# A decoder trunk on one core: GpSimd's chunk of the wide convolution starts with the first gates, VectorE's share moves, the short convolution's products move one chunk kind later

**Profiler page.** One profiled execution on the slowest core, in us unless ns is written; L12 is line 12 of the kernel. 1 busy time (PEld: TensorE's weight loads), 2 busy tenths in 40 slices (PEclk: granted clock), 3 DMA queues, 4 the chain that ended last, 5 costly groups with the idle time before them and its releaser, 6 DMA issues.

```text
span 2048.0 us, 38853 instructions
## 1 busy us (share of the span) xinstructions
PE 2012.5 (98%) x16572; PEld 1971.4 (96%) x16572; DVE 1231.0 (60%) x1667; ACT 781.3 (38%) x1209; POOL 380.1 (19%) x238
## 2 busy tenths in 40 slices
PE   7999999999999999999999999999999999999998
PEld 7999999999999999999999989999989999999998
DVE  5998678755546543355559876787455555533445
ACT  5314433653533342233233235346444333322332
POOL 0794000211103000000309920002111120000003
PEclk9999999999999999999999999999999999999999
DMA  7222222222322222222432221232223222222223
GB/s 263 80 103 76 71 93 83 83 96 83 124 84 103 94 86 93 98 83 79 142 124 93 89 81 63 94 104 86 73 102 126 83 104 82 92 93 93 93 77 129
DMA packets 38290, 199.51 MB, mean 97 GB/s; under 512 B 9298, under 2 KB 10450, under 8 KB 19664
## 3 DMA queue, kind: packets, MB, share of 16 engines
q1 hardware_dynamic: 29376, 180.03, 25.0%
q10 hardware_dynamic: 8784, 17.57, 2.5%
HBM read 187.42 MB, written 12.29 MB: 98 GB/s over the span
## 4 chain that ended last, share of the span: by engine, by line
PE 85%; DVE 11%; ACT 2%; issue 1%; DMA 0%; POOL 0%; ACTq 0%; DVEq 0%; POOLq 0%
PE acc L606 80%; DVE cacc L1320 2%; DVE wlo L1326 2%; DVE q L1317 1%; ACT tmp L987 1%; PE m L707 1%; PE m L694 1%; DVE sct L1320 1%; DVE gt L1317 1%; PE m L720 1%; PE m L623 1%; PE m L822 0%; PE m L794 0%; PE m L832 0%; PE m L782 0%
## 5 line engine op out<-in xcount | busy, mean ns | idle before, releaser
L606 PE MATMUL acc<-xhi,wlo 128*128 128x260 f32 x3680 | 753.9, 286 | 12.2 <-DVE xlo L1307 9.9
L606 PE MATMUL acc<-xhi,whi 128*128 128x260 f32 x3680 | 742.8, 283 | 0.0
L606 PE MATMUL acc<-xlo,whi 128*128 128x260 f32 x3680 | 742.0, 283 | 0.0
L606 PEld LDWEIGHTS acc<-xhi,wlo 128*128 128x128 f32 x3680 | 570.8, 189 | 26.4 <-DVE wlo L1293 9.8
L606 PEld LDWEIGHTS acc<-xhi,whi 128*128 128x128 f32 x3680 | 568.9, 189 | 0.0
L606 PEld LDWEIGHTS acc<-xlo,whi 128*128 128x128 f32 x3680 | 568.6, 189 | 0.0
L1326 DVE TENSOR_TENSOR wlo<-raw,whi 128x1024 fp32r<-128x1024 f32 (+3 forms) x344 | 436.7, 1278 | 36.3 <-ACT whi L1004 34.9
L1004 ACT ACTIVATE whi<-raw 128x1024 fp32r<-128x1024 f32 (+3 forms) x344 | 331.9, 994 | 238.6 <-PE acc L606 189.4
L987 ACT ACTIVATE gt<-gt 128x520 f32<-128x520 f32 x226 | 144.3, 639 | 212.1 <-DVE gt L1317 207.2
L1317 DVE TENSOR_TENSOR gt<-acc,rstd 128x520 f32<-128x520 f32 x80 | 55.8, 698 | 198.2 <-PE acc L606 185.9
L606 PE MATMUL acc<-hhi,whi 128*128 128x260 f32 x704 | 141.6, 282 | 0.0
(11 more groups left out here) (224 smaller groups left out, 2172.6 us busy)
## 6 DMA issues: line engine op xcount, KB each, us to landing
raw<-in_wt SPq DMA_DIRECT2D x142, 1024.0 KB, 4.8
raw<-in_wt SPq DMA_DIRECT2D x16, 768.0 KB, 4.0
raw<-in_wt SPq DMA_DIRECT2D x16, 640.0 KB, 3.7
x<-yt ACTq DMA_DIRECT2D x2, 2080.0 KB, 9.3
yt<-x ACTq DMA_DIRECT2D x16, 260.0 KB, 2.0
x<-in_xt SPq DMA_DIRECT2D x4, 520.0 KB, 6.9
yt<-in_xt SPq DMA_DIRECT2D x1, 2080.0 KB, 16.9
s<-in_gs ACTq DMA_DIRECT2D x4, 512.0 KB, 3.7
```

What stands on the lines that cost most here:

```text
L606: ins = nc.tensor.matmul(out[:, h], a, b[:, h * TH:h * TH + TH], start=first and n == 0, stop=last and n == 2)
```

**Old kernel.**

| | before |
|---|---|
| median of three runs | 2051.53 us (2046.03 to 2051.7) |
| profiled execution, its time | 2049.75 us |
| profiled execution, its span | 2048.0 us |
| PE busy | 2012.5 us (98%) |
| DVE busy | 1231.0 us (60%) |
| POOL busy | 380.1 us (19%) |
| POOL's chunk of the wide convolution, layer 0 | starts at 61.7 us, last step starts at 175.4 us |
| DVE, six products of one short-convolution chunk, while POOL works | 123.28 to 127.46 us |
| the same for the last chunk, after POOL's last step | 177.68 to 180.16 us |
| POOL adds the chunks, layer 0 | starts at 351.9 us |

**Computes.**

```python
xn = rms_norm(x, norm_mix)
proj = xn @ w_in
(sc_h, sc_b, sc_c, cf_a, cf_b, aq, ak, av, gq, gk, gv, gg, ga, gates) = jnp.split(proj, IN_SPLIT_POINTS, axis=-1)
conv_u, new_sc = causal_dwconv(sc_buf, sc_c * sc_h, conv_short)               # 3 taps, 512 channels
o_a = sc_b * conv_u
c, new_cf = causal_dwconv(cf_buf, cf_a * jax.nn.sigmoid(cf_b), conv_conf, conv_conf_b)   # 31 taps, 512 channels
o_b = jax.nn.silu(layer_norm(c, conf_ln_g, conf_ln_b))
q = rope(rms_norm(aq...)); k = rope(rms_norm(ak...)); v = av
o_c, new_k, new_v = sliding_window_attention(q, k, v, ...)                     # 128-query blocks
...
merged = sum over r of sigmoid(gate_r) * (o_r @ w_branch[r])
x = x + merged @ w_out;  x = x + SwiGLU(rms_norm(x))
```

**Change tried.** POOL waits, before its chunk, until DVE has evacuated slot 25 (`acc_out` at S_GATE_A). DVE's 93 taps are spread anew: 53 instead of 40 before slot 26, one a slot in slots 26 to 39 and three a slot from 40 on, so that the last one falls in slot 48 instead of 53. The six products of the short convolution stand behind the evacuation of slot kind scb instead of scc. The attention groups 2 to 7 take other slots.

```diff
-ATT = [S_AV + n for n in (7, 9, 11, 13, 19, 21, 24, 28)]
+ATT = [S_AV + n for n in (7, 9, 12, 14, 17, 19, 22, 25)]
...
-for _first, _last, _m in ((4, 7, 3), (8, 9, 4), (10, 17, 2), (20, 21, 2), (29, 29, 2), (30, 33, 1), (34, 37, 2),
-                          (38, 41, 1), (42, 53, 3)):
+for _first, _last, _m in ((4, 5, 5), (6, 7, 4), (8, 9, 5), (10, 11, 4), (12, 15, 2), (16, 17, 1), (20, 20, 2),
+                          (21, 21, 1), (22, 22, 3), (23, 23, 1), (26, 38, 1), (39, 39, 1), (40, 53, 3)):
...
                             st.need(tt(scu[:, c, W1 - 1:W1 - 1 + SEQ], tmp[:, c % 2, 0:SEQ], y[:, 0:SEQ], ALU.mult,
                                        "sc_written"))
 
+                        elif kind == "scb":
+                            y = sct[:, c % 2]
+                            out_of(n, tmp[:, c % 2])
+                            st.need(("sc_written", c + 1))
                             w = [par_("cs", c * W1 + i) for i in range(W1)]
                             for i in range(W1):
                                 up, us = scu[:, c, i:i + SEQ], scs[:, i, c]
...
                                     stt(y[:, 0:SEQ], up, w[i], y[:, 0:SEQ], ALU.mult, ALU.add)
                                     stt(y[:, SEQ:T], us, w[i], y[:, SEQ:T], ALU.mult, ALU.add)
                             st.settled()
-                        elif kind == "scb":
-                            y = sct[:, c % 2]
-                            st.need(out_of(n, tmp[:, c % 2]))
+                            st.need(("acc_out", n + 1))
                             tt(y, y, tmp[:, c % 2], ALU.mult, "sc_o")
...
+                    g.wait_ge(s["acc_out"], at("acc_out", layer) + S_GATE_A)
                     g.wait_ge(s["cf_written"], at("cf_written", layer) + KB)
                     g.wait_ge(s["ss_mm"], at("ss_mm", layer) + 1)
```

**Estimate beforehand.** PE, busy for 98% of the span, was taken to set the time. About 18 us of waits and clock loss, less 6 for new waits, less 3 for interference, gave about 9 us gained: 2042 us, between 2031 and 2053.

**After the run.** About level: a run takes 0.18% less time than it did.

The changed kernel takes 2045.48 us, the median of 13 runs (2043.14 to 2046.41). The kernel before, run 13 times beside it, takes 2047.62 us. The ratio is 0.9982, with a 95% interval of 0.9975 to 0.999. So the gain is real and small: 0.0018 of 2047.6 is 3.7 us, where about 9 us had been forecast. The profiled execution took 2044.12 us, with a span of 2042.2 us where the trace of before has 2048.0.

A forecast was written before the change was run, and what follows sets the result against it.

The forecast's parts named there:

- the outcome that had been given 0.27: Whole kernel: time within 0.3% of the kernel before, chance 0.27, beside 0.62 for faster and 0.11 for slower.
- The wait for qz goes: Ahead of slot 16: products (4.2 us) and a tap leave, so PE's qz wait of 3.6 us a layer should go.
- The clock follows: Attention stretch: PE's clock of 0.97 and 0.93 costs about 1.5 and 3.5 us; most of this loss should go.
- New waits of 1 us at slot 19, 1.4 at slot 20 and 0.5 near slot 27: Products between scb evacuation and split, later sample softmax and copy: new PE waits of 3 us a layer.
- The wait for prob goes: Attention stretch: PE's prob wait of 1.6 to 2.3 us goes; 6.1 us in all counted within reach.
- GpSimd's interference in the first gates, 3 us allowed for both layers: Slots 26 to 45: POOL's interference moves where DVE idled a third of the time; mostly absorbed, 3 us allowed.
- The taps as a neutral move: Ahead of slot 26: 13 more taps, 9.7 us, mostly ahead of slot 12, where DVE has idle time.

The follow-up runs named there:

- run 13: Not a run's label: the text says the kernel before was run 13 times beside the changed kernel, and takes 2047.62 us.

**Why the prediction was right in direction and too high in its gain.**

**The main cause of the measured outcome.** GpSimd's late start alone takes the kernel from about 2048 to 2039.3 us, as its interference leaves the stretch in which DVE was saturated, and with it goes PE's wait for qz, the queries of the sample tokens (7.1 us over both layers). The other parts of the change give 6 us of that back: with them the kernel took 2045.5 us. Of the parts undone singly, the new spread of taps from slot 26 on gives back the most. With those taps alone put back, the changed kernel took 2037.5 us, 8.0 us less.

**The number.** The prediction said 2042 us, between 2031 and 2053, and gave 0.62 to a gain of over 0.3%. The measured 2045.5 us lies in the range, but the gain is 0.18%, the outcome that had been given 0.27. That the time missed by only 3.5 us is in part luck: the 9 us were taken off 2051.5 us, a median of three runs, and the median of 13 runs of the same kernel is 2047.6.

**The wait for qz goes: right, for the wrong part of the change.** The prediction let the 3.57 us a layer go because the products and a tap leave slot 16. They do go. But with the late start alone there was no qz wait either, and with the products put back in the changed kernel there was none. Without interference DVE's work ahead of qz is shorter (the six products take 2.5 instead of 4.2 us, and taps and splits shrink too), and that was enough.

**The clock follows: right where it was looked at.** The 50 us windows with 0.97 and 0.93 went to 1.00 once PE no longer stood for 3.57 us in them. But a wait of 2.8 us arose in the windows from 250 and from 1260 us, and their clock is 0.97; with the taps from slot 26 on put back and that wait at 1.66 us, both are at 1.00. The prediction counted the whole 5 us of clock as gained. Over the span the clock rose from 0.995 to 0.997, which by my estimate is 0.002 of 2048, about 4 us.

**New waits of 1 us at slot 19, 1.4 at slot 20 and 0.5 near slot 27: mis-sized.** The products now stand behind the evacuation of the scb slots, and this was to cost 3 us a layer. The changed kernel waits for 0 us at slot 19, 0.18 at slot 20 and 1.34 after slot 27, 1.5 us in all. The first two are smaller presumably because DVE had no arrears; no run isolates this. These errors would have made the kernel faster than forecast.

**The wait for prob goes: the term that failed.** PE waits for prob, the scaled attention probabilities of a group, before it transposes them. The prediction took all of these 6.1 us as within reach, and put only 0.5 us near slot 27 in their place. It counted the waits of 1.61 and 2.28 us after slot 24, which do go, and passed over the wait of 1.1 us a layer behind a group that has two short branch slots after its scores. The new attention slots give two groups that position, and their waits stand after slots 32 and 40. All waits for prob came to 10.4 us. With GpSimd's chunk cut to one tap, so that hardly anything interferes, these two still cost 1.05 us each, 4.2 us for both layers.

**GpSimd's interference in the first gates, 3 us allowed for both layers: the second half of the same failure.** Cutting GpSimd's chunk in the changed kernel took it from 2045.5 to 2037.2 us, so the interference costs 8.3 us. The step that misled was to reason from DVE's idle share, a third of that stretch. PE does not wait for DVE's sum of work there but for a chain of scores, maximum, exponentials and scaling, each released by the one before. In the chain behind the longest wait an instruction of four elements a partition took 1.24 instead of 0.17 us, as a GpSimd addition had begun 0.09 us ahead of it; with two smaller encounters later in the chain this made a wait of 1.05 us one of 2.83. Idle time elsewhere in the slot does not help a chain.

**The taps as a neutral move: wrong.** The prediction saw in the taps only 9.7 us of extra DVE work, mostly in idle time ahead of slot 12, and these cost little or nothing: with the taps ahead of slot 26 put back alone the time was 2043.6 us against 2045.5, and the intervals overlap. It did not look at the taps behind slot 26 at all. There the shift changed which of DVE's instructions meet one of GpSimd's: with those taps put back, the same two 128x4 instructions took 0.38 and 0.20 us instead of 1.24 and 0.52, and the wait after slot 40 shrank from 2.83 to 1.66 us.

**What stays open.** The parts do not add up. The new taps cost 10.3 us on top of the late start alone (2039.3 to 2049.6), and 15.9 us once the new attention slots are there too (2032.9 to 2048.8); with the products also moved they cost 6.2 us (2039.3 to 2045.5). The moved products cost 6.4 us with the old taps (2032.9 to 2039.3) and gain 3.3 us with the new ones (2048.8 to 2045.5), late start and new attention slots given. The waits for prob and the clock carry most of the differences, but not all: two kernels whose PE waits sum to the same 23.4 us and whose clocks are equal (0.999) differ by 2.1 us of span (2037.3 and 2035.2). For two groups, those that wait after slots 32 and 40, the slowed instructions add up to the difference of the waits wherever two kernels were compared instruction by instruction. Why the encounters fall better in one variant than in another is open.

**What to carry to other kernels.**

Work that slows a neighbouring engine belongs where the neighbour has neither saturation nor a short chain that the bounding engine waits for. A low busy share by itself is not slack: GpSimd's chunk cost 8.3 us in a stretch where DVE had been idle for a third of the time. When a change bundles a start time with a rebalancing of work and new slots, run each alone with the start time: here the bundle took 2045.5 us, the start time alone 2039.3, and start time with the new attention slots 2032.9. A chain between two matmuls should be given slots by the PE time that they really hold, as two slots of 24 matmuls are worth 5.9 us and two of 48 are worth twice that.

**What the runs showed of the hardware that was not expected.**

What GpSimd adds to a VectorE instruction does not scale with that instruction's size. It depends on which of GpSimd's two instructions is under way, its addition (two inputs in SBUF) or its scaling (one tensor), and on how much of it is left. In the changed kernel, in order of time:

```profile
196.09 1.27 POOL L1794 TENSOR_TENSOR cacc<-cacc,ssum 128x512 f32<-128x512 f32 x1
...
196.13 2.31 DVE L1326 TENSOR_TENSOR wlo<-raw,whi 128x1024 fp32r<-128x1024 f32 x1
...
256.77 1.57 POOL L1791 TENSOR_SCALAR ssum<-cfu,pr 128x512 f32<-128x512 f32 x1
...
257.52 0.74 DVE L1320 SCALAR_TENSOR_TENSOR cacc<-cfu,pr,cacc 128x512 f32<-128x512 f32 x1
258.18 1.22 DVE L1326 TENSOR_TENSOR wlo<-raw,whi 128x1024 fp32r<-128x1024 f32 x1
```

The wlo (the low part of a split weight tile) that began 0.04 us into an addition took 2.31 us instead of 1.22, and a 128x4 instruction 0.09 us into one (at 265.41 us) took 1.24 instead of 0.17: about 1.1 us for either. A tap and a wlo that began inside a scaling took no longer than alone. Over both layers of this kernel, 26 instructions with two SBUF inputs (taps, wlo, prob and 128x4) began during an addition, and each took longer by the rest of that addition, less 0.12 to 0.19 us. Another 78 began during a scaling: 67 of them took at most 0.1 us longer and the other 11 took 0.3 to 0.41 us longer, though up to 2.57 us of the scaling were left.

This makes the time depend on which instructions meet, and that often repeats from layer to layer but need not. The wait after slot 32 was 3.03 us in layer 0 and 3.04 us in layer 1 of one kernel, and 1.06 and 1.05 us in another with the same taps in those slots. With only the taps ahead of slot 26 put back, the wait after slot 40 was 2.83 us in layer 0 and 1.87 us in layer 1.

A wait of a few microseconds can cost more than itself. The waits for prob in the changed kernel sum to 10.4 us and those with the taps from slot 26 on put back to 7.4, a difference of 3.0 us, while the spans differ by 7.0 us (2042.2 less 2035.2). The clock was 0.997 and 0.999 over the span, and 0.002 of 2040 us is the 4 us that are left. But the clock does not hang on these waits alone. With GpSimd's chunk cut to one tap they sum to 4.2 us and the clock over the span was 0.997 all the same. It was 0.76 from 480 to 485 us, and the records show PE busy for all of the 45 us from 440 us on.
